# Expert layers: scatter products accumulated in four PSUM banks, gathers from the unchanged residual rows, and half of one weight chunk loaded ahead

**Profiler page.** One profiled execution on the slowest core, in us unless ns is written; L12 is line 12 of the kernel. 1 busy time (PEld: TensorE's weight loads), 2 busy tenths in 40 slices (PEclk: granted clock), 3 DMA queues, 4 the chain that ended last, 5 costly groups with the idle time before them and its releaser, 6 DMA issues.

```text
span 1584.9 us, 24014 instructions
## 1 busy us (share of the span) xinstructions
PE 1509.3 (95%) x9279; PEld 852.7 (54%) x9279; DVE 617.2 (39%) x1433; ACT 444.1 (28%) x1246; POOL 132.4 (8%) x286
## 2 busy tenths in 40 slices
PE   9999989999999898899999999999999999898897
PEld 6877777533333333334977877766543333333332
DVE  4589993322222122123633444554421323122123
ACT  3488872211111111112243142231311211111112
POOL 1222231100000000001001202230000000000000
PEclk9999999999999999999999999999999999999999
DMA  9668778799999999999634957697999999999996
GB/s 343 223 213 274 244 226 363 240 423 427 426 423 428 427 425 427 428 424 400 233 140 148 344 176 248 179 272 291 355 425 425 425 426 425 428 426 426 428 424 264
DMA packets 112621, 542.37 MB, mean 342 GB/s; under 512 B 9452, under 2 KB 34228, under 8 KB 80242
## 3 DMA queue, kind: packets, MB, share of 16 engines
q1 hardware_dynamic: 95414, 485.20, 76.1%
q0 software_dynamic: 16800, 55.53, 11.6%
q10 hardware_dynamic: 316, 0.37, 0.1%
HBM read 524.81 MB, written 16.45 MB: 342 GB/s over the span
## 4 chain that ended last, share of the span: by engine, by line
PE 60%; DMA 22%; DVE 10%; ACT 5%; issue 2%; POOL 1%; SPq 0%; DVEq 0%; ACTq 0%; POOLq 0%
PE bank L1152 19%; DMA ring<-in_moe_w_gate_up 11%; PE bank L1174 10%; DMA arena<-in_moe_w_gate_up 8%; PE bank L1557 6%; PE bank L1486 3%; PE bank L1459 3%; PE bank L965 3%; PE bank L1577 3%; PE bank L1137 2%; DMA arena<-sample_queries 2%; PE bank L1852 2%; PE bank L1163 2%; DVE arena L2754 1%; ACT arena L2230 1%
## 5 line engine op out<-in xcount | busy, mean ns | idle before, releaser
L1152 PE MATMUL bank<-ring,arena 128*64 128x512 f32 x1536 | 342.9, 599 | 26.8 <-DMA ring<-in_moe_w_gate_up 26.8
L1152 PEld LDWEIGHTS bank<-ring,arena 128*64 128x64 f32 x1536 | 113.7, 138 | 251.4 <-issue 246.2
L1557 PE MATMUL bank<-hT,ring 128*128 128x264 f32 x928 | 221.3, 390 | 0.2
L2589 DVE TENSOR_TENSOR arena<-arena,bank 128x512 f32<-128x512 f32 x32 | 34.3, 1073 | 419.8 <-ACT arena L1980 419.8
L1557 PEld LDWEIGHTS bank<-hT,ring 128*128 128x128 f32 x928 | 170.9, 190 | 32.1 <-issue 3.2
L1174 PE MATMUL bank<-ring,arena 128*32 128x512 f32 x1536 | 170.9, 594 | 1.9 <-DMA ring<-in_moe_w_down 0.6
L1980 ACT ACTIVATE arena<-bank 128x512 f32<-128x512 f32 x32 | 19.1, 597 | 431.4 <-PE bank L1152 431.4
L1152 PE MATMUL bank<-arena 128*64 128x512 f32 x512 | 116.8, 608 | 12.5 <-DMA arena<-in_moe_w_gate_up 12.5
L2530 DVE SCALAR_TENSOR_TENSOR arena<-arena 128x1024 f32<-128x1024 f32 x30 | 38.5, 1284 | 179.5 <-ACT arena L1991 179.5
L1174 PEld LDWEIGHTS bank<-ring,arena 128*32 128x32 f32 x1536 | 49.2, 110 | 105.8 <-issue 99.5
L2520 DVE TENSOR_TENSOR X<-X,bank 128x512 f32<-128x512 f32 x128 | 80.5, 681 | 42.4 <-PE bank L1163 42.4
(11 more groups left out here) (389 smaller groups left out, 1736.0 us busy)
## 6 DMA issues: line engine op xcount, KB each, us to landing
ring<-in_moe_w_gate_up SPq DMA_DIRECT2D x56, 2048.0 KB, 25.1
ring<-in_moe_w_gate_up SPq DMA_DIRECT2D x76, 1024.0 KB, 17.6
ring<-in_moe_w_down SPq DMA_DIRECT2D x32, 2048.0 KB, 24.3
arena<-in_moe_w_gate_up SPq DMA_DIRECT2D x28, 2048.0 KB, 23.0
ring<-in_attn_qkv SPq DMA_DIRECT2D x18, 2048.0 KB, 11.9
ring<-in_moe_w_down SPq DMA_DIRECT2D x32, 1024.0 KB, 23.9
arena<-in_moe_w_down SPq DMA_DIRECT2D x12, 2048.0 KB, 26.9
ring<-in_ssm_in_proj SPq DMA_DIRECT2D x10, 2048.0 KB, 14.7
```

What stands on the lines that cost most here:

```text
L1152: mm = pe.matmul(bank[j][e * SLOTS:(e + 1) * SLOTS, :], Xg[:, 4 * half + k, 2 * (p % 2) + e, :], weights(2 * half + e, p, kept_used)[:, k, ...
L1557: mm = pe.matmul(bank[i % 2][:, 0:T], wv[:, k, (i % 4) * P:(i % 4 + 1) * P], hT[:, k, :], start=(n == 0), stop=(n == DT - 1))
```

**Timings so far.**

| what | value |
|---|---|
| time, median of 3 runs | 1591.06 us (1589.0 to 1594.57) |
| profiled execution, its own time | 1586.9 us |
| its span | 1584.9 us |
| TensorE (PE) busy | 1509.3 us, 95% |
| VectorE (DVE) busy | 617.2 us, 39% |
| ScalarE (ACT) busy | 444.1 us, 28% |
| DMA moved | 542.37 MB, 342 GB/s on average |
| chain that ended last, by engine | PE 60%, DMA 22%, DVE 10%, ACT 5% |
| granted TensorE clock, mean | 0.993 |

**Reference program.**

```python
def hier_moe(t, w_route_group, w_route_expert, w_gate_up, w_down):
    ...
    combine = jax.nn.one_hot(grp, N_EXPERT_GROUPS, dtype=f32)[:, :, None] * (g_gate * inner)[:, None, :]
    out = jnp.zeros(t.shape, f32)
    for g in range(N_EXPERT_GROUPS):
        gu = jnp.einsum('td,edf->tef', t, w_gate_up[g])
        act = jax.nn.silu(gu[..., :D_EXPERT].astype(f32)) * gu[..., D_EXPERT:].astype(f32) * combine[:, g, :, None]
        out = out + jnp.einsum('tef,efd->td', act.astype(t.dtype), w_down[g], preferred_element_type=f32)
    return out.astype(t.dtype)
...
    xp = xp + hier_moe(rmsnorm(xp, norm_ffn[i]).reshape(-1, D_MODEL), *moe_params).reshape(xp.shape)
    xs = xs + hier_moe(rmsnorm(xs, norm_ffn[i]).reshape(-1, D_MODEL), *moe_params).reshape(xs.shape)
```

**Modification.** The normed copy xn_e is gone. The gathers read the residual rows X, which stay unchanged until the layer ends, every fourth column as weights; the row's scale is multiplied into the one-hot matrix (Pr). The scatter products of all pairs accumulate in banks 4 to 7 and are added to X once, so the gathers of the loop move to banks 2 and 3, which they share with down. The residual sum stays in xT, so hT is free for its half of a kept chunk earlier. The 8 KB of a partition that xn_e held take the second half of chunk 21. The sum of the sample rows is taken into X ahead of the last pair's down, and the final norm's weights go to a ring slot.

```diff
-        xn_e = m(2, D)
-        xn_e_end = m.at
-        gfin = Area(m.at + D)(D)
+        gfin = ring[:, (MOE_SLOT[1] + 3) % RING, 0:D]
         Xg = m(DT, 4, SLOTS)
         Pm = m(TILES, 4, FREE)
+        Pr = m(TILES, 4, FREE)
...
+        part_21 = m(PART)
...
+        SUM_BANK = ((4, 5), (7, 6))
...
-                    if half is not None:
+                    if q is None and c == KEPT - 2:
+                        if half:
+                            sp.sem_inc(done, 16)
+                            return
+                        part = slice(0, CH - PART)
+                    elif half is not None:
...
-                sp.wait_ge(s_oc, DT * (l + 1))
-                sp.dma_start(kept[1], fixed[:, CH // 2:CH]).then_inc(s_xld, 16)
+                        sp.dma_start(kept[0], fixed[:, 0:CH // 2]).then_inc(s_aux, 16)
+                        if l == 0:
+                            sp.wait_ge(s_g, XT_TILES)
+                        else:
+                            sp.wait_ge(kvst, kv_stores(NGRP))
+                        sp.dma_start(part_21, gu[bass.ds(7, 1), 1].rearrange("o p n -> (o p) n")[:, CH - PART:CH]).then_inc(s_aux, 16)
                 sp.wait_ge(s_ot, 8 * l + 6)
                 sp.wait_ge(m_ex, 3 * l + 1)
-                sp.dma_start(kept[0], fixed[:, 0:CH // 2]).then_inc(s_aux, 16)
+                sp.dma_start(kept[1], fixed[:, CH // 2:CH]).then_inc(s_xld, 16)
                 sp.wait_ge(m_R, l + 1)
                 more = sp.value_load(more_i[0:1, 0:1], min_val=0, max_val=ROUNDS - 1)
...
+                def up_rows(half, e, p, k, j, kept_used):
+                    at = k * 2 * DE + j * DE - (CH - PART)
+                    if not kept_used and (half, e, p) == (1, 1, 3) and at >= 0:
+                        return part_21[:, at:at + DE]
+                    return weights(2 * half + e, p, kept_used)[:, k, j * DE:(j + 1) * DE]
+
+                def channels(t, d):
+                    q, k = d // 4, d % 4
+                    return X[:, t, 512 * q:512 * q + 512].rearrange("r (p k) -> r k p", k=4)[:, k, :]
...
                 def gather(i):
 
-                    out = bank[4 + i % 2][:, 0:16 * FREE].rearrange("p (d e t s) -> p d e t s", d=2, e=4, t=TILES)
+                    out = bank[2 + i % 2][:, 0:16 * FREE].rearrange("p (d e t s) -> p d e t s", d=2, e=4, t=TILES)
                     for c in range(2):
                         d = 2 * i + c
                         for t in range(TILES):
-                            mm = pe.matmul(out[:, c, :, t, :], xn_e[:, t, d * P:(d + 1) * P], Pm[:, t, :, :],
+                            mm = pe.matmul(out[:, c, :, t, :], channels(t, d), Pr[:, t, :, :],
...
-                                               weights(2 * half + e, p, kept_used)[:, k, j * DE:(j + 1) * DE],
+                                               up_rows(half, e, p, k, j, kept_used),
...
-                def scatter(t, q, b):
+                def scatter(t, q, first=False, last=False):
 
                     r = slice(t * SLOTS, (t + 1) * SLOTS)
-                    pe.matmul(bank[b][:, :], CmT[r, :], ysl[r, q, :], start=True, stop=True).then_inc(s.sc, 1)
-
-                def down(q, it, p, kept_used, ks=range(4)):
+                    mm = pe.matmul(bank[SUM_BANK[t][q]][:, :], CmT[r, :], ysl[r, q, :], start=first, stop=last)
+                    if last:
+                        mm.then_inc(s.sc, 1)
...
+                            if gathered:
+                                pe.wait_ge(s.xg, it * 8 + 4 * (p // 2) + 8)
...
-                pe.wait_ge(s.peq, 1)
+                pe.wait_ge(s.peq, 2)
+                pe.wait_ge(s_xa, 12 * l + 6)
                 for i in range(4):
                     if i == 3:
                         pe.wait_ge(s.xg, 1)
                     gather_pair(i, 0, (4, 5, 6, 4)[i]).then_inc(s.ga, 1)
                 token_counts()
-                pe.wait_ge(s_xa, 12 * l + 6)
...
+                        if h == 1 and last:
+                            pe.wait_ge(s.ys, it * 4 + p + 2)
+                            for q in range(2):
+                                samples_so_far(q)
...
                             pe.wait_ge(s.y, it * 8 + 2 * p + 2)
-                            pe.wait_ge(s.acc, it * 16 + 4 * p + 1)
                             for j in js:
-                                scatter(j % 2, j // 2, (6, 7, 4, 5)[j])
+                                scatter(j % 2, j // 2, first and h == 1)
...
                         def samples_so_far(q):
-                            pe.matmul(bank[4 + q][0:NS, :], selT[:, :], acc_s[:, q, :], start=True, stop=False)
+                            pe.matmul(bank[2 + q][0:NS, :], selT[:, :], acc_s[:, q, :], start=True, stop=True).then_inc(s.sc, 1)
...
                             scatter_second_half()
+                        if h == 1 and not last:
+                            pe.wait_ge(s.xg, it * 8 + 4 * f + 5)
+                            gather(2)
+                            pe.wait_ge(s.xg, it * 8 + 4 * f + 6)
+                        elif at_end:
+                            pe.wait_ge(s.ys, it * 4 + p + 4)
...
-                            for i in range(2, 4):
-                                pe.wait_ge(s.xg, it * 8 + 4 * f + 3 + i)
-                                gather(i)
-                        if at_end:
-                            samples_so_far(1)
+                            pe.wait_ge(s.cpt, it * 4 + p + 2)
+                            gather(3)
+                            pe.wait_ge(s.xg, it * 8 + 4 * f + 7)
...
+                residual_rows(l, 1)
                 act.wait_ge(m_ge, 3 * l + 1)
-                act.wait_ge(s_ot, 8 * l + 6)
-                for t in (2, 0, 1):
-                    r = ROWS[t]
-                    for q in range(2):
-                        rows = xn_e[0:r, t, :] if t < 2 else xn_s[0:r, :]
-                        ins = act.activation(rows[:, 512 * q:512 * q + 512].rearrange("r (k p) -> r k p", k=4),
-                                             bank[(5, 1)[q] + t][0:r, :].rearrange("r (p k) -> r k p", k=4),
-                                             ACT.Copy, scale=rstd[0:r, t:t + 1])
-                    ins.then_inc(n_xn, 1)
+                for q in range(2):
+                    ins = act.activation(xn_s[0:NS, 512 * q:512 * q + 512].rearrange("r (k p) -> r k p", k=4),
+                                         bank[(5, 1)[q] + 2][0:NS, :].rearrange("r (p k) -> r k p", k=4),
+                                         ACT.Copy, scale=rstd[0:NS, 2:3])
+                ins.then_inc(n_xn, 1)
 
...
-                        v.tensor_tensor(hT[:, d, :], tmp[l], old, ALU.add).then_inc(s_oc, 1)
+                        v.tensor_tensor(old, tmp[l], old, ALU.add).then_inc(s_oc, 1)
...
-                def slots(col, of=rk):
+                def slots(n, col, of=rk):
 
                     for t in range(2):
                         ins = v.tensor_tensor(Pm[:, t, :, :], slot_no[:, 0:FREE].unsqueeze(1).to_broadcast([P, 4, FREE]),
                                               bc(of[:, t, col].unsqueeze(2), 4, FREE), ALU.is_equal)
                     ins.then_inc(s.peq, 1)
+                    v.wait_ge(s.peq, n * 2 + 1)
+                    v.tensor_tensor(Pr[:, :, :, :], Pm[:, :, :, :],
+                                    rstd[:, 0:TILES].unsqueeze(2).unsqueeze(3).to_broadcast([P, TILES, 4, FREE]),
+                                    ALU.mult).then_inc(s.peq, 1)
...
-                v.sem_inc(s.acc, 5)
+                v.memset(acc_s[:, :, :], 0.0).then_inc(s.ys, 2)
...
-                            add(n, range(2), (6, 7))
...
                         v.wait_ge(s.gu, n * 2 + 4)
-                        v.tensor_tensor(act_r[:, :].rearrange("s (k p) -> s k p", k=4),
-                                        sg[:, :].rearrange("s (p k) -> s k p", k=4),
+                        act_r = sg[:, :].rearrange("s (k p) -> s k p", k=4)
+                        v.tensor_tensor(act_r, act_r,
                                         bank[1][:, :].rearrange("s (p k) -> s k p", k=4), ALU.mult).then_inc(s.act, 1)
-                        if h == 1:
-                            if not last:
-                                add(n, range(2), (6, 7))
-                                for i in range(2):
-                                    tokens(it + 1, i)
-                            add(n, range(2, 4), (6, 7, 6, 7))
-                            if not last:
-                                for i in range(2, 4):
-                                    tokens(it + 1, i)
-                        elif not first:
-                            add(n, range(4), (6, 7, 4, 5))
-                        else:
+                        if h == 1 and last:
+                            for q in range(2):
+                                v.wait_ge(s.sc, q + 1)
+                                add_sample_rows(q, 2 + q, s.ys)
+                        elif h == 1:
```

(136 more changed lines are left out.)

9 lines of the change are left out of this document (removed).

**Estimate beforehand.** The prediction took the DMA weight stream at 426 GB/s to set the end of each expert layer. Its terms, 4.9 - 2.4 - 0.6 = 1.9 us less, gave 1589.0 us, with 1582 to 1597 as the range.

**Effect.** Slower: a run takes 3.1% more time than it did.

The changed kernel takes 1641.71 us (median of 4 runs, 1639.89 to 1644.59), the kernel before 1592.82 us (4 runs): a ratio of 1.031 with a 95% interval of 1.028 to 1.034. It is 49 us slower. The profiled spans are 1640.9 and 1584.9 us.

What follows compares the result with a forecast made beforehand.

Steps and rivals of the forecast that it cites:

- what TensorE has to spare: Expert layers: a group of four experts takes TensorE 51.3 us, its weights 59.1 us, leaving about 8 us to spare.
- The rival that was named: Gathers loading every fourth element of X: 3.75 us doubles, each layer starts 3.7 us later, about 1596.5 us; slower given 0.19.
- The later start of the gathers: Ahead of the experts: residual-row copies 0.8 us and new product Pr 0.4 us delay the first gather, 1.2 us a layer.
- The waits from sharing banks: Gathers in banks 2 and 3: a wait or two more, about 1 us, an estimate, should move nothing.
- The end of a layer: At each layer's end, a wait for the sample rows was to add perhaps 0.3 us.
- the additions of scattered products which left VectorE: In the expert layers, 32 additions into X leave VectorE; this should move nothing.
- the 1.9 us that were to be gained: Whole kernel: net gain forecast, 4.9 - 2.4 - 0.6 = 1.9 us less.
- The 4.9 us of bytes ahead of the stream: Half of chunk 21, 1.05 MB, lands during the mixer: 2.5 us saved in each layer, 4.9 us in all.

**Why the prediction was wrong.**

The forecast was 1589.0 us, with 1582 to 1597 as the range; the kernel took 1641.71.

**The main cause.** The gathers load as weights every fourth float32 of a row, and such a load of 128 columns takes 328 ns instead of 193. With neighbouring columns and everything else of the change in place the kernel took 1593.38 us; with every fourth column as the only thing taken from the change, the kernel before took 1633.27 us (1591.23 us without it). So the columns cost 42 us by themselves and 48 us beside the rest of the change. The Trainium skill, SBUF — State Buffer, section "Door 1: The DMA port swizzle", says that SBUF has lines of 16 bytes and that reads run at full bandwidth with at least two hits in a line. The loads agree: 191 ns for neighbouring columns, 196 with two of them in 16 bytes, 328 with one. That page also counts four float32 as a stride that is free; here it is not, and the measurement decides.

**The step that failed: what TensorE has to spare.** The prediction set 51.3 us of TensorE work in a group of four experts against 59.1 us of weights, and put the spare at 8 us in every group. But the stream doesn't carry a whole layer: about 21 MB (an estimate: eight chunks of 2.1 MB and the down weights of two experts) are loaded or under way when the experts begin, and while TensorE works these off it is the one that sets the pace (in the kernel before it was busy 99.42 of 100 us from 400 to 500 us). What a layer had to spare is what TensorE waited for weights in the whole of it. Before, from 300 to 740 us, that was 20.4 us by the waits (who waited for whom, us, times, longest):

```profile
PE bank L1152 <- DMA ring<-in_moe_w_gate_up: 13.6, 10, 2.7
PE bank L1152 <- DMA arena<-in_moe_w_gate_up: 6.2, 3, 2.7
...
PE bank L1174 <- DMA ring<-in_moe_w_down: 0.6, 1, 0.6
```

By the groups it was 39.3 us for gate and up in both layers (26.8 + 12.5), not the 128 us of 8 us in each of 16 groups. Against it stand, in both layers, 76.1 us more of gathers (147.2 - 71.1), 14.2 us more of down (256.8 against 242.6), which ran partly at the lower clock, and 5.8 us in which the gathers waited for the copy of CmT or for the new one-hot product: 96.1 us. Less the 39.3 us that were spare, about 57 us are left. That is a rough estimate, since the busy times of groups overlap: from the first gather to the norm behind the experts the layers took 24.9 us more (469.1 against 444.2) and 25.7 us more (469.1 against 443.4), 50.6 of the 56.0 us by which the spans differ. Of the rest, 3.5 us lie ahead of the end of layer 0's output projection (290.83 against 287.35 us), where the kernel with neighbouring columns is as late (290.86), so they are not the gathers'. TensorE now sets the end of the experts: in the changed kernel it waited 0.4 us for expert weights in both layers together.

**The rival that was named was the right mechanism, mis-sized.** The prediction said that every fourth element of X as weights might double the 3.75 us of the first gathers, and priced that at 3.7 us a layer, 1596.5 us in all. The doubling came (7.71 us). But the whole first group of layer 0 grew by 11.2 us (56.1 against 44.9), since its other gathers doubled too (24 of them took 5.78 us instead of 2.81) and the clock fell, and the sum left out the gathers of the seven later groups, which 8 us to spare would have hidden: 3.92 + 2.05 + 2.12 us in a group instead of 1.97 + 1.77.

**The clock.** TensorE's granted clock went to 1.2 GHz during the first gathers of layer 0 and stayed there into gate and up, by the windows of the changed kernel (start:end us, busy time of PE, PEld, DVE, ACT, POOL, clock, DMA share, GB/s):

```profile
300.00:302.00 2.00, 2.00 (x9) 2.00 (x9) 0.33 (x2) 0.00 (x0) 0.00 (x0) 1.00 0.94 226
302.00:304.00 2.00, 2.00 (x10) 2.00 (x10) 0.97 (x5) 0.00 (x0) 0.00 (x0) 0.52 0.58 129
304.00:306.00 2.00, 2.00 (x10) 2.00 (x10) 1.06 (x6) 0.00 (x0) 0.00 (x0) 0.50 0.03 9
306.00:308.00 2.00, 2.00 (x10) 1.96 (x9) 0.75 (x4) 0.00 (x0) 0.00 (x0) 0.50 0.00 0
308.00:310.00 2.00, 2.00 (x7) 0.69 (x8) 0.90 (x5) 0.00 (x0) 0.00 (x0) 0.50 0.00 0
310.00:312.00 2.00, 2.00 (x8) 0.56 (x6) 1.43 (x8) 1.49 (x2) 0.00 (x0) 0.50 0.02 8
312.00:314.00 2.00, 2.00 (x10) 0.56 (x8) 0.52 (x3) 0.00 (x0) 0.00 (x0) 0.92 0.54 156
```

The first 32 products of gate and up took 9.11 us there, where they took 7.02 before. The first buffers came back later for it too: DMA stood still from 304 to 312 us; with neighbouring columns its share was back at 0.46 from 306 to 308. The clock fell again in later groups: it was 0.50 from 422 to 424 us, where down took 8.49 us instead of 7.00. The spread columns bring this about: from 300 to 310 us the clock was 0.60 here, 0.54 in the kernel before with spread columns and 1.00 in the changed one with neighbouring columns. What the clock costs and what the slower loads cost by themselves was not taken apart. The Trainium skill, TensorE: Matmul & The Clock Gate, Part 1, says that a gate sets this clock by how busy TensorE has been; this trace doesn't bear that out by the busy time of the profile, which was 2.00 of 2.00 us while the clock fell and the loads ran one behind another.

**The other steps.** The later start of the gathers was put at 1.2 us a layer and was 0.8: from the end of the output projection of layer 0 to the first gather, 9.16 us against 8.33. The waits from sharing banks were put at about 1 us a group; with neighbouring columns a group took 51.8 us against 51.3. The end of a layer was to get 0.3 us longer and didn't: 13.2 us from the last gate and up of layer 0 to the norm, against 13.6. That the additions of scattered products which left VectorE would move nothing fits, though no run takes them alone: with neighbouring columns the whole change gave a ratio of 1.0012 (0.9994 to 1.0029). That interval ends 1.0 us below the kernel before, so the 1.9 us that were to be gained weren't there even so. The 4.9 us of bytes ahead of the stream were not seen: with neighbouring columns and without the early half the kernel took 1597.08 us, 3.7 us more, but its interval (1.0005 to 1.0046) overlaps the one with the half, and the mean granted clock was below 0.990 in 8 of its 12 runs against 3 of 12; and in layer 0 TensorE waited 16.0 us for gate and up weights without the early half and 16.6 us with it, so the half shortened no wait that can be seen.

**What to carry to other kernels.**

Before a change reads an operand of TensorE with a gap between columns, price the load: with 16 bytes from one float32 column to the next it took 1.7 times as long (328 against 191 ns), with 8 bytes next to nothing more (196), so put a permutation into an engine that has time, as the scaled copy before did. What an engine has to spare under a stream is the sum of its waits for that stream over the whole stage; a rate against a rate overstates it where buffers start full. Where a rival names a slower form of an instruction, price it for every use of the line and not for the first one alone.

**What was not expected of the hardware.**

- The spread loads didn't follow the clock: 32 gathers took 7.71 us from 299.99 us on, mostly at 1.2 GHz (0.241 us each), and 24 took 5.85 us (0.244 each) from 324.54 us on, where the granted clock was 1.00 up to 329 us.
- The clock fell while TensorE was counted as busy all the time: 2.00 of 2.00 us from 302 to 304 us, at 0.52. With neighbouring columns and the rest of the change in place it stood at 1.00 from 300 to 310 us.
- The product of the gate and the up half takes VectorE 688 ns instead of 1073. Two things are new in it: ScalarE writes the gate in the order in which VectorE reads it, and the product overwrites the gate; no run tells them apart. It gave no time here that could be told apart.
